# The chunked RWKV scan of a two-block network: matrices cleared once, the state scaled on ScalarE, the first level of the inverse finished on TensorE

## The chip, the cores and the metric

The kernel runs on one core of a Trainium2 chip. The metric is the device time of one execution in microseconds. The time before is a median of three runs.

## The reference, cut to what matters

The program is two transformer blocks of width 1024 over 512 tokens (256 of context, 256 latent). The change touches only the RWKV layer of the second block, whose recurrence runs over the tokens for 8 heads of width 64, once forwards and once backwards:

```
def step(S, inp):
    r_t, w_t, k_t, v_t, a_t, b_t = inp
    sa = jnp.einsum('bhij,bhj->bhi', S, a_t)
    S = (S * w_t[:, :, None, :] + sa[..., None] * b_t[:, :, None, :]
         + v_t[..., None] * k_t[:, :, None, :])
    return S, jnp.einsum('bhij,bhj->bhi', S, r_t)
```

The kernel does 128 tokens of two heads at a time. Inside such a chunk the recurrence becomes matrix products and one triangular inverse.

## The kernel before, in words

**Units.** `Rwkv` cuts the scan into 32 units: 4 chunks of 128 tokens, 4 pairs of heads (`j`), 2 directions (`d`). A unit owns one of `NS` = 4 sets of buffers, unit n that of n modulo 4. In the trace the buffers of set 0 are all called `rwa`; those of the others are `rwMM`, `rwXX`, `rwWU`, `rwT`, `rwXF`, `rwRA`, `rwEB` (set 3 keeps `T1` in `nv`).

**Order of the work.** `run` (line 2694) writes one instruction stream for each engine by hand. A unit starts every 5 rounds (`APART`), a round has 4 slots, and `to(r, slot)` says in which round and slot of the unit a piece is put. In one slot the oldest unit comes first. A unit takes 20 rounds on TensorE, so four units are under way and their pieces alternate on each engine; every engine works strictly in that order, and a piece that waits holds up all behind it on its engine. The rounds have no clock: they go as fast as the waits let them.

**One unit.** ScalarE makes decay factors (`sm`, `EI`, `EB`, lines 2935 to 2945). VectorE makes `RA` and `KB` (2991 to 2996). `mm_pe` forms the score matrices and `copy_predicated` (2984) writes their triangle into `MM`, which GpSimd cleared for that unit (3058). `MC` holds the two diagonal 64 x 64 blocks of each head. The inverse of (I - M) is then built in 7 levels, i = 0 to 6. At level i GpSimd masks `MC` into `ML` (3066); TensorE multiplies (`t`, 2839); ScalarE copies the product to `T1` (2958); TensorE multiplies again (`xx`, 2862 to 2865); VectorE adds the result to `XX` (3017). `XX` holds the inverse and its transpose. Level 0 differs: its `t` multiplies `ML` with the identity `IC` alone, and VectorE adds the identity twice to make both halves of `XX` (3006 and 3008). Level 5 writes its sum into the diagonal blocks of a 128 x 128 `XF` (3020 to 3025), and level 6 fills the one off-diagonal block. `wu0_pe` and `wu1` (2886) apply the inverse, `y` gives the output and the addition to the state. VectorE multiplies the state `ST` by a decay at round 3 (2999, "ts") and again at round 20 (3037, "end").

**TensorE's order in five rounds of the steady state**, with the unit's own round in brackets: y's first half (17), wu1 (18), xx of level 4 (13), t of level 2 (8), mm (3), t of level 5 (14), xx of level 2 (9), y's second half (19), xx of level 5 (15), t of level 3 (10), t of level 0 (5), kbt transposes (5), wu0 (16), t of level 6 (16), xx of level 3 (11), t of level 1 (6), xx of level 6 (17), t of level 4 (12), xx of level 1 (7), mm (2).

**Forms.** A product of 64 x 64 blocks uses one quarter of the array ("64\*64" in the trace: rows by columns), the score products half of the rows ("64\*128"), y's second half half of the columns ("128\*64"), the rest all of it ("128\*128"). Each fp32 matmul stands in the trace as two records.

Of the kernel before, what the change touches and what calls it, by code (L numbers as in the profile page):

```python
# [15 lines left out]
P = 128  # L16
# [2433 lines left out]
class Rwkv:  # L2450
# [18 lines left out]
    def late(self, st):  # L2469
# [7 lines left out]
        with ExitStack() as s1:  # L2477
# [7 lines left out]
        size = dict(EB=[P, 129], RA=[P, 256], KBt=[P, 2, P], MM=[P, 2, 512], WU=[P, 2, P], XF=[P, 2, P], XX=[P, 2, 2, 64],  # L2485
                    T1=[P, 2, 64], sm=[P, 3])
# [15 lines left out]
        self.IC = self.A[:, at + 384:at + 448]  # L2502
        self.todo = [(step, d, j) for step in range(4) for j in range(4) for d in range(2)]
# [109 lines left out]
    def act(self, e):  # L2613
# [20 lines left out]
        S.meet(e, a, "prep")  # L2634
        self.run(e, self.unit_act, self.close_act)
# [17 lines left out]
    def dve(self, e, beside, amid):  # L2653
# [18 lines left out]
        e.memset(self.ST[:, :, :, :], 0.0).then_inc(*v.up())  # L2672
# [3 lines left out]
    def pool(self, e):  # L2676
# [133 lines left out]
    def unit_pe(self, e, n, step, d, j, B):  # L2810
# [11 lines left out]
        for i, li in self.levels():  # L2822
# [9 lines left out]
            if i:  # L2832
                e.wait_ge(*S.dve.at(("x", n, i - 1)))
            if li:
                e.wait_ge(*S.pool.at(("ml", n, i)))
                e.wait_ge(*S.pool.at("compact"))
                for hh in range(2):
                    for b in both:
                        ins = e.matmul(ps[b, hh * 64:(hh + 1) * 64], ML[b, hh, :], XX[b, 0, hh, :] if i else self.IC[b, :], True, True)
# [12 lines left out]
            else:  # L2852
# [21 lines left out]
        e.wait_ge(*S.dve.at(("ts", n)))  # L2874
# [10 lines left out]
        for hh in range(2):  # L2885
            ins = e.matmul(ps[:, hh * 64:(hh + 1) * 64], XF[:, hh, :], WU[:, 0, hh * 64:(hh + 1) * 64], True, True)
# [23 lines left out]
    def wu0_pe(self, e, n, RA, MM, state, v):  # L2910
# [4 lines left out]
        e.wait_ge(*S.dve.at(("ts", n)))  # L2915
# [6 lines left out]
    def unit_act(self, e, n, step, d, j, B):  # L2922
# [4 lines left out]
        EB, EI, KBt, T1, WU, sm = (B[k] for k in ("EB", "EI", "KBt", "T1", "WU", "sm"))  # L2927
# [39 lines left out]
        g.banks.done(("wu1", n), a.now())  # L2967

    def unit_dve(self, e, n, step, d, j, B):
# [4 lines left out]
        EB, EI, RA, KB, MM, ML, XX, XF, sm = (B[k] for k in ("EB", "EI", "RA", "KB", "MM", "ML", "XX", "XF", "sm"))  # L2974
# [23 lines left out]
        yield from to(3, 2)  # L2998
# [3 lines left out]
        yield from to(5, 1)  # L3002
        one = mid(self.IC[:, :], 2, 64)
        e.wait_ge(*S.pool.at(("ml", n, 0)))
        e.wait_ge(*S.pe.at(("kbt", n)))
        e.tensor_tensor(XX[:, 1, :, :], ML[:, :, :], one, ADD).then_inc(*v.up())
        e.wait_ge(*S.pe.at(("t", n, 0)))
        e.tensor_tensor(XX[:, 0, :, :], two(g.banks.of(("lev", n, 0))[:, 0:128]), one, ADD).then_inc(*v.up(("x", n, 0)))
        g.banks.done(("lev", n, 0), v.now())
        for i, li in self.levels()[1:]:  # L3010
# [3 lines left out]
            e.wait_ge(*v.at(("x", n, i - 1)))  # L3014
            if li > 1:
                xx = XX[:, :, :, :].rearrange("p q h n -> p (q h n)")
                e.tensor_tensor(xx, xx, ps[:, 0:256], ADD).then_inc(*v.up(("x", n, i)))
            elif li:
                x0 = XX[:, 0, :, :].rearrange("p h n -> p (h n)")
                e.tensor_tensor(x0, x0, ps[:, 0:128], ADD).then_inc(*v.up())  # L3020
                e.wait_ge(*S.pool.at("compact"))
                for b in (slice(0, 64), slice(64, 128)):
                    e.tensor_tensor(XF[b, :, b], XX[b, 1, :, :], two(ps[b, 128:256]), ADD).then_inc(*v.up(("x", n, i)))
            else:
                e.tensor_copy(XF[src, :, dst], two(ps[src, 0:128])).then_inc(*v.up(("x", n, i)))
            g.banks.done(("xx", n, i), v.now())
        yield from to(20, 0)
        if step < 3:
            last = e0 + (P - 1 if d == 0 else 0)
            e.wait_ge(*S.pe.at(("st", n)))  # L3030
            e.wait_ge(*S.pe.at(("y", n)))
            e.wait_ge(*v.at(("ts", n)))
            for lo in (0, 64):
                q = slice(lo, lo + 64)
                e.tensor_tensor(state[q, q], state[q, q], g.banks.of(("y", n))[q, P + lo:P + lo + 64], ADD).then_inc(*v.up())
            e.wait_ge(*v.now())
# [1270 lines left out]
```

## Time and profile before

| what | value |
|---|---|
| median of 3 runs | 2501.73 us (2499.76 to 2503.27) |
| profiled execution, its own time | 2503.71 us |
| its span | 2501.9 us |
| granted TensorE clock over the span | 0.962 |
| TensorE matmul busy | 2294.3 us, 92%, 14854 records |
| VectorE busy | 1773.9 us, 71%, 3451 instructions |
| ScalarE busy | 1054.5 us, 42%, 2069 instructions |
| GpSimd busy | 339.2 us, 14%, 534 instructions |

The page gives busy time of each engine, which is an average over stages with different limits. The ends of matmuls are modelled, so that a group of matmuls counts as busy until its last result has come out, and a busy TensorE is not one at its peak. What counts for a stage is when the next group starts.

### The profile page before, as it was taken

To read this page: it belongs to the slowest core of one execution; us is meant where nothing else is said; L and a number is where in the kernel's file an instruction comes from. 1 tells how busy PE (TensorE), PEld (TensorE's weight loads), DVE (VectorE), ACT (ScalarE), POOL (GpSimd) and SP (SyncE) were. 2 spreads that over 40 slices of the span, in tenths; PEclk is the share of its full clock that TensorE was granted. 3 is DMA by queue.
4 is the path that set the end of the run, shared out by engine and by line. 5 is a ranking of instruction groups with operands and counts; after the bars stand their busy time and mean duration, and the time that the engine had idled before them with its cause. 6 is when DMAs were issued, how large, how long until landed. Compare 5 with 4: busy or idle time off the path is not lost.

```text
span 2501.9 us, 38518 instructions
## 1 busy us (share of the span) xinstructions
PE 2294.3 (92%) x14854; PEld 1692.6 (68%) x14854; DVE 1773.9 (71%) x3451; ACT 1054.5 (42%) x2069; POOL 339.2 (14%) x534
## 2 busy tenths in 40 slices
PE   6899999799989799989999899999899998998996
PEld 3678777454887689934454577775667775667775
DVE  5976786687747687824758677775688875748995
ACT  4222222233221434413134344442477773446884
POOL 0111110100000011000200233330112210002220
PEclk9999999899999899989998999999899999998998
DMA  8566663242326478712111000001389982126995
GB/s 333 203 210 210 202 210 135 105 143 76 118 68 222 146 263 272 242 42 67 42 42 35 18 3 3 3 2 35 115 309 345 333 297 106 51 82 214 343 337 193
DMA packets 114919, 386.46 MB, mean 154 GB/s; under 512 B 20144, under 2 KB 22320, under 8 KB 114480
## 3 DMA queue, kind: packets, MB, share of 16 engines
q1 hardware_dynamic: 76496, 275.81, 31.5%
q0 software_dynamic: 34848, 95.47, 11.5%
q10 hardware_dynamic: 3392, 12.72, 1.3%
q8 instruction: 118, 1.93, 0.3%
q14 instruction: 65, 0.53, 0.1%
HBM read 389.16 MB, written 26.21 MB: 166 GB/s over the span
## 4 chain that ended last, share of the span: by engine, by line
PE 40%; DVE 11%; DMA 8%; ACT 4%; issue 3%; POOL 1%; DVEq 0%; ACTq 0%; SPq 0%; POOLq 0%
PE ps L144 37%; DMA RG<-in_w 6%; DVE moe0wl L156 2%; PE ps L147 2%; DVE moe1wl L156 2%; DMA AR<-in_a 1%; DVE f2wl L156 1%; ACT moe0wh L153 1%; DVE acc L164 1%; DVE H L164 1%; ACT moe1wh L153 1%; DMA moe0back<-moe_outs 0%; DVE X L164 0%; POOL rwWU L156 0%; ACT H L153 0%
## 5 line engine op out<-in xcount | busy, mean ns | idle before, releaser
L144 PE MATMUL ps<-H,RG 128*128 128x256 f32 (+2 forms) x1088 | 357.2, 489 | 14.0 <-ACT H L153 14.0
L164 DVE SCALAR_TENSOR_TENSOR acc<-AR,cs,acc 128x512 f32<-128x512 f32 x420 | 295.3, 746 | 39.1 <-DMA AR<-in_a 36.9
L144 PEld LDWEIGHTS ps<-H,RG 128*128 128x128 f32 (+1 forms) x1088 | 204.7, 193 | 149.8 <-issue 132.6
L156 DVE TENSOR_TENSOR moe0wl<-RG,moe0wh 128x1024 fp32r<-128x1024 f32 x144 | 173.6, 1219 | 41.2 <-ACT moe0wh L153 36.4
L153 ACT ACTIVATE moe0wh<-RG 128x1024 fp32r<-128x1024 f32 x144 | 150.9, 1061 | 73.0 <-DMA RG<-in_w 43.1
L203 POOL DMA_DIRECT2D AR<-in_a x152 | 81.6, 537 | 682.9 <-DVE acc L164 584.8
L156 DVE TENSOR_TENSOR moe1wl<-RG,moe1wh 128x1024 fp32r<-128x1024 f32 x120 | 144.4, 1219 | 21.9 <-ACT moe1wh L153 19.1
L153 ACT ACTIVATE f1wh<-RG 128x1024 fp32r<-128x1024 f32 x66 | 69.8, 1062 | 203.2 <-PE ps L144 203.2
L144 PE MATMUL ps<-f1hh,f1wh 128*128 128x512 f32 x352 | 140.9, 400 | 4.6 <-DVE f1hl L156 4.6
L153 ACT ACTIVATE moe1wh<-RG 128x1024 fp32r<-128x1024 f32 x120 | 126.0, 1060 | 45.3 <-DMA RG<-in_w 29.0
L144 PE MATMUL ps<-f1hl,f1wh 128*128 128x512 f32 x352 | 138.9, 395 | 0.0
L144 PE MATMUL ps<-f1hh,f1wl 128*128 128x512 f32 x352 | 138.6, 394 | 0.0
L144 PE MATMUL ps<-f2hh,f2wh 128*128 128x256 f32 x352 | 103.6, 294 | 13.7 <-DVE f2wl L156 8.5
L156 DVE TENSOR_TENSOR f1wl<-RG,f1wh 128x1024 fp32r<-128x1024 f32 x66 | 80.4, 1220 | 32.7 <-ACT f1wh L153 32.6
L144 PE MATMUL ps<-f2hh,f2wl 128*128 128x256 f32 x352 | 101.5, 288 | 0.0
L144 PE MATMUL ps<-f2hl,f2wh 128*128 128x256 f32 x352 | 101.4, 288 | 0.0
L153 ACT ACTIVATE f2wh<-RG 128x1024 fp32r<-128x1024 f32 x66 | 69.0, 1056 | 46.0 <-PE ps L144 46.0
L156 DVE TENSOR_TENSOR f2wl<-RG,f2wh 128x1024 fp32r<-128x1024 f32 x66 | 80.3, 1220 | 10.9 <-ACT f2wh L153 9.7
L144 PE MATMUL ps<-moe0wh,moe0xh 128*128 128x512 f32 x184 | 78.4, 426 | 8.5 <-DVE moe0wl L156 8.5
L156 DVE TENSOR_TENSOR rwXX<-rwXX,ps 128x256 f32<-128x256 f32 (+1 forms) x120 | 47.2, 394 | 52.6 <-PE ps L144 51.6
L144 PE MATMUL ps<-rwa 64*64 64x64 f32 (+3 forms) x1228 | 76.9, 240 | 7.8 <-POOL rwa L156 4.7
L144 PEld LDWEIGHTS ps<-f1hh,f1wh 128*128 128x128 f32 x352 | 67.1, 191 | 24.1 <-DVE f1hl L156 5.8
(637 smaller groups left out, 5686.0 us busy)
## 6 DMA issues: line engine op xcount, KB each, us to landing
RG<-in_w SPq DMA_DIRECT2D x524, 512.0 KB, 4.9
AR<-in_a POOLq DMA_DIRECT2D x152, 512.0 KB, 3.8
moe0back<-moe_outs ACTq DMA_DIRECT2D x4, 1024.0 KB, 8.0
CT<-in_consts ACTq DMA_DIRECT2D x1, 2546.0 KB, 14.1
X<-in_x ACTq DMA_DIRECT2D x1, 2048.0 KB, 11.7
moe_rows<-moe0ht POOLq DMA_DIRECT2D x4, 512.0 KB, 5.3
moe1back<-moe_outs ACTq DMA_DIRECT2D x2, 1024.0 KB, 5.9
X<-in_ctx ACTq DMA_DIRECT2D x1, 1024.0 KB, 5.7
```

What stands on the lines that cost most here:

```text
L144: return Silent() if self.e is None else self.e.matmul(out, lhs, rhs, start=start, stop=stop, skip_group_check=True)
L147: return Silent() if self.e is None else self.e.transpose(out, x, ident)
L153: return Silent() if self.e is None else self.e.activation(out, x, f, **k)
L156: return Silent() if self.e is None else self.e.tensor_tensor(out, a, b, op)
L164: return Silent() if self.e is None else self.e.scalar_tensor_tensor(out=out, in0=a, scalar=s, in1=b, op0=op0, op1=op1)
L203: return Silent() if self.e is None else self.e.dma_start(out, src)
```

## The change

- `sm`, three factors of each unit, is computed for all units at once before the scan (6 activations).
- `MM` of the four sets is cleared once, ahead of the scan, and no longer for each unit.
- Both scalings of the state go from VectorE to ScalarE, at rounds 4.2 and 20.1.
- Level 0: TensorE adds the identity four times side by side (`quads`, 256 columns), `ML` by way of the identity (128 columns) and its transpose, all into one bank, and ScalarE copies the 256 columns to `XX`. VectorE's two additions go, and GpSimd's masks of the later levels no longer wait for `XX`.
- Level 5 is one addition of 256 columns on VectorE like the levels before it. `XF` shrinks to 64 columns a head; GpSimd copies `XX` into it at round 15.2.
- `wu1` becomes, for each of two heads, one 64\*64 product and one 128\*64 product in place of one 128\*128 product.
- ScalarE's `EB` of unit n waits for `out` of unit n - 4 in place of `end`.

```
@@ act, before the run
+        for d in range(2):
+            at = 63 if d == 0 else 64
+            mc = self.CU[d].rearrange("p j (c n) -> p j c n", n=P)[:, :, :, at]
+            e.activation(self.sm[:, d, 0, :, :], mc, ACT.Copy, scale=self.DECAY).then_inc(*a.up())
...
@@ pool, before the run
         for B in self.sets:
-            e.memset(B["XF"][:, :, :], 0.0).then_inc(*o.up("compact"))
+            e.memset(B["MM"][:, :, :], 0.0).then_inc(*o.up("zeros"))
@@ unit_pe, t of level i
             if i:
-                e.wait_ge(*S.dve.at(("x", n, i - 1)))
-            if li:
+                e.wait_ge(*(S.dve if i > 1 else S.act).at(("x", n, i - 1)))
+            if i == 0:
                 e.wait_ge(*S.pool.at(("ml", n, i)))
                 e.wait_ge(*S.pool.at("compact"))
+                quads = lambda b, c0, c1: ps[b, c0 * 64:c1 * 64].rearrange("p (h n) -> p h n", n=64)
+                for b in both:
+                    e.matmul(quads(b, 0, 4), self.IC[b, :], mid(self.IC[b, :], 4, 64), True, False)
+                for b in both:
+                    e.matmul(quads(b, 2, 4), self.IC[b, :], ML[b, :, :], False, True)
                 for hh in range(2):
                     for b in both:
-                        ins = e.matmul(ps[b, hh * 64:(hh + 1) * 64], ML[b, hh, :], XX[b, 0, hh, :] if i else self.IC[b, :], True, True)
+                        ins = e.matmul(ps[b, hh * 64:(hh + 1) * 64], ML[b, hh, :], self.IC[b, :], False, True)
...
@@ unit_pe, wu1
         for hh in range(2):
-            ins = e.matmul(ps[:, hh * 64:(hh + 1) * 64], XF[:, hh, :], WU[:, 0, hh * 64:(hh + 1) * 64], True, True)
+            cols = slice(hh * 64, (hh + 1) * 64)
+            e.matmul(ps[src, cols], XX[src, 1, hh, :], WU[src, 0, cols], True, True)
+            ins = e.matmul(ps[dst, cols], XF[:, hh, :], WU[:, 0, cols], True, True)
@@ unit_act
-        e.activation(sm[:, 0:1], mc, ACT.Copy, scale=self.DECAY).then_inc(*a.up())
-        e.activation(sm[:, 2:3], mc, ACT.Copy, scale=-self.DECAY).then_inc(*a.up())
-        e.activation(sm[:, 1:2], mc, ACT.Exp, scale=-self.DECAY).then_inc(*a.up())
-        e.wait_ge(*a.now())
+        e.wait_ge(*a.at("sm"))
...
-            e.wait_ge(*S.dve.at(("end", n - self.NS)))
+            e.wait_ge(*S.dve.at(("out", n - self.NS)))
+            e.wait_ge(*a.at(("end", n - self.NS)))
...
+        yield from to(4, 2)
+        e.wait_ge(*(a.at(("end", n - 8)) if step else S.dve.at("state")))
+        e.activation(state, state, ACT.Copy, scale=sm[:, 1:2]).then_inc(*a.up(("ts", n)))
         yield from to(5, 2)
         e.wait_ge(*S.pe.at(("kbt", n)))
+        e.activation(B["XX"].rearrange("p q h n -> p (q h n)"), g.banks.of(("lev", n, 0))[:, 0:256], ACT.Copy).then_inc(*a.up(("x", n, 0)))
+        g.banks.done(("lev", n, 0), a.now())
...
+        yield from to(20, 1)
+        if step < 3:
+            last = e0 + (P - 1 if d == 0 else 0)
+            e.wait_ge(*S.dve.at(("added", n)))
+            e.activation(state, state, ACT.Copy, scale=EB[:, last:last + 1]).then_inc(*a.up(("end", n)))
@@ unit_dve
-        e.tensor_scalar(state, state, sm[:, 1:2], None, MUL).then_inc(*v.up(("ts", n)))
...
-        e.tensor_tensor(XX[:, 1, :, :], ML[:, :, :], one, ADD).then_inc(*v.up())
-        e.tensor_tensor(XX[:, 0, :, :], two(g.banks.of(("lev", n, 0))[:, 0:128]), one, ADD).then_inc(*v.up(("x", n, 0)))
...
-            if li > 1:
+            if li:
                 xx = XX[:, :, :, :].rearrange("p q h n -> p (q h n)")
                 e.tensor_tensor(xx, xx, ps[:, 0:256], ADD).then_inc(*v.up(("x", n, i)))
...
-                e.tensor_copy(XF[src, :, dst], two(ps[src, 0:128])).then_inc(*v.up(("x", n, i)))
+                e.wait_ge(*S.pool.at(("xf", n)))
+                e.tensor_copy(XF[src, :, :], two(ps[src, 0:128])).then_inc(*v.up(("x", n, i)))
...
-            e.tensor_scalar(state, state, EB[:, last:last + 1], None, MUL).then_inc(*v.up())
@@ unit_pool
-        yield from to(1, 1)
-        if n >= self.NS:
-            e.wait_ge(*S.pe.at(("y", n - self.NS)))
-        e.memset(MM[:, :, :], 0.0).then_inc(*o.up(("mz", n)))
...
-                e.wait_ge(*S.dve.at(("x", n, 0)))
...
+        yield from to(15, 2)
+        if n >= self.NS:
+            e.wait_ge(*S.pe.at(("wu1", n - self.NS)))
+        e.wait_ge(*S.dve.at(("x", n, len(LEVELS) - 2)))
+        e.tensor_copy(XF[:, :, :], XX[:, 1, :, :]).then_inc(*o.up(("xf", n)))
```

## Rows read from the trace of the kernel before

**Rows 1.** Stretch, length, busy of PE, PEld, DVE, ACT, POOL; clock, DMA share, GB/s.
```profile
1425.00:1685.00 260.00, 246.72 (x4571) 202.44 (x4566) 190.72 (x614) 114.04 (x459) 94.41 (x190) 1.00 0.01 3
```

**Rows 2.** Chain of waits from 1535 to 1560 us: start, duration, what.
```profile
1539.09 7.57 PE ps L144 x142
...
1548.12 0.46 POOL rwa L156
...
1548.71 7.57 PE ps L144 x142
```

**Rows 3.** Timeline of TensorE, 1541 to 1551 us: start, duration, engine, line, operation.
```profile
1541.15 0.49 PE L144 MATMUL ps<-rwRA,rwst 128*128 128x128 f32 x2
...
1541.70 0.56 PE L144 MATMUL ps<-rwWU,rwXF 128*128 128x64 f32 x4
1542.19 0.45 PE L144 MATMUL ps<-rwXX,rwT 64*64 64x64 f32 x8
1542.47 0.40 PE L144 MATMUL ps<-rwT,rwXX 64*64 64x64 f32 x8
1542.70 0.40 PE L144 MATMUL ps<-rwXX,rwWU 64*64 64x64 f32 x8
1543.03 0.70 PE L144 MATMUL ps<-rwa 64*128 64x256 f32 x4
1543.66 0.45 PE L144 MATMUL ps<-rwXX,rwWU 64*64 64x64 f32 x8
...
1545.20 0.39 PE L144 MATMUL ps<-rwMM,rwvk 128*64 128x128 f32 x4
1545.52 0.45 PE L144 MATMUL ps<-rwXX,rwT 64*64 64x64 f32 x8
...
1546.27 0.40 PE L144 MATMUL ps<-rwa 64*64 64x64 f32 x8
...
1547.88 0.40 PE L144 MATMUL ps<-nv,rwXX 64*64 64x64 f32 x8
...
1549.53 0.68 PE L144 MATMUL ps<-rwa 64*64 64x64 f32 x16
1550.14 0.70 PE L144 MATMUL ps<-rwRA,rwXX 64*128 64x256 f32 x4
1550.77 0.49 PE L144 MATMUL ps<-rwRA,rwst 128*128 128x128 f32 x2
```

**Rows 4.** Timeline of TensorE, 1691 to 1692 us.
```profile
1691.03 0.40 PE L144 MATMUL ps<-rwT,rwXX 64*64 64x64 f32 x8
1691.36 0.44 PE L144 MATMUL ps<-rwa 128*64 128x128 f32 x4
```

**Rows 5.** Timeline of VectorE, 1541 to 1551 us.
```profile
1547.68 0.29 DVE L156 TENSOR_TENSOR rwa<-ps,rwa 128x128 f32<-128x128 f32 x1
...
1549.46 0.27 DVE L156 TENSOR_TENSOR rwXX<-rwbb,rwT 128x128 f32<-128x128 f32 x1
```

**Rows 6.** Timeline of ScalarE, 1541 to 1551 us.
```profile
1547.07 0.39 ACT L153 ACTIVATE rwa<-ps 128x256 f32<-128x256 f32 x1 [0.31 <-PE ps L147]
1547.35 0.39 ACT L153 ACTIVATE rwEB<-H,rwsm 128x128 f32<-128x128 f32 x1
...
1549.20 0.28 ACT L153 ACTIVATE rwa<-ps 128x128 f32<-128x128 f32 x1 [0.56 <-PE ps L144]
```

**Rows 7.** Groups of GpSimd's instructions, 1396 to 1715 us.
```profile
L182 POOL MEMSET rwMM<- 128x1024 f32 x23 | 21.9, 952 | 0.0
```

**Rows 8.** Timeline at the scan's start: the first clearing, the first mask.
```profile
1373.62 0.95 POOL L182 MEMSET rwa<- 128x1024 f32 x1
...
1382.66 0.77 DVE L176 COPY_PREDICATED rwa<-CT,ps 128x256 f32<-128x256 uint32 x2
```

**Rows 9.** All instructions on the state: ns min/median/max, first and last start.
```profile
L161 DVE TENSOR_SCALAR rwst<-rwst,rwsm x24: 279/476/480, 1398.7 to 1690.1; 128x128 f32<-128x128 f32 x24
```

**Rows 10.** Timeline of the scan's last units, 1690 to 1765 us.
```profile
1696.67 0.45 PE L144 MATMUL ps<-rwXX,rwT 64*64 64x64 f32 x8 [1.17 <-DVE rwk L156]
```

More of the change, by code:

```diff
@@ L2484, in late @@
         self.ST = g.sb(st, "rwst", [P, 2, 4, P])
-        size = dict(EB=[P, 129], RA=[P, 256], KBt=[P, 2, P], MM=[P, 2, 512], WU=[P, 2, P], XF=[P, 2, P], XX=[P, 2, 2, 64],
-                    T1=[P, 2, 64], sm=[P, 3])
+        size = dict(EB=[P, 129], RA=[P, 256], KBt=[P, 2, P], MM=[P, 2, 512], WU=[P, 2, P], XF=[P, 2, 64], XX=[P, 2, 2, 64],
+                    T1=[P, 2, 64])
         self.sets, at = [{}], 0
@@ L2671, in dve @@
         S.meet(e, v, "prep")
-        e.memset(self.ST[:, :, :, :], 0.0).then_inc(*v.up())
+        e.memset(self.ST[:, :, :, :], 0.0).then_inc(*v.up("state"))
         self.run(e, self.unit_dve, self.close_dve, amid)
@@ L2832, in unit_pe @@
             if i:
-                e.wait_ge(*S.dve.at(("x", n, i - 1)))
-            if li:
+                e.wait_ge(*(S.dve if i > 1 else S.act).at(("x", n, i - 1)))
+            if i == 0:
                 e.wait_ge(*S.pool.at(("ml", n, i)))
                 e.wait_ge(*S.pool.at("compact"))
+                quads = lambda b, c0, c1: ps[b, c0 * 64:c1 * 64].rearrange("p (h n) -> p h n", n=64)
[3 more added lines that the diff above has]
+                    e.matmul(quads(b, 2, 4), self.IC[b, :], ML[b, :, :], False, True)
                 for hh in range(2):
                     for b in both:
-                        ins = e.matmul(ps[b, hh * 64:(hh + 1) * 64], ML[b, hh, :], XX[b, 0, hh, :] if i else self.IC[b, :], True, True)
+                        ins = e.matmul(ps[b, hh * 64:(hh + 1) * 64], ML[b, hh, :], self.IC[b, :], False, True)
+            elif li:
+                e.wait_ge(*S.pool.at(("ml", n, i)))
+                for hh in range(2):
+                    for b in both:
+                        ins = e.matmul(ps[b, hh * 64:(hh + 1) * 64], ML[b, hh, :], XX[b, 0, hh, :], True, True)
             else:
@@ L2926, in unit_act @@
         mc = cu[:, 63:64] if d == 0 else cu[:, 64:65]
-        EB, EI, KBt, T1, WU, sm = (B[k] for k in ("EB", "EI", "KBt", "T1", "WU", "sm"))
+        EB, EI, KBt, T1, WU = (B[k] for k in ("EB", "EI", "KBt", "T1", "WU"))
+        sm = self.sm[:, d, :, j, ch]
+        state = self.ST[:, d, j, :]
         src, dst = self.halves(d)
@@ L2967, in unit_act @@
         g.banks.done(("wu1", n), a.now())
+        yield from to(20, 1)
[3 more added lines that the diff above has]
+            e.activation(state, state, ACT.Copy, scale=EB[:, last:last + 1]).then_inc(*a.up(("end", n)))
+        else:
+            a.note(("end", n))
     def unit_dve(self, e, n, step, d, j, B):
@@ L2973, in unit_dve @@
         mc = cu[:, 63:64] if d == 0 else cu[:, 64:65]
-        EB, EI, RA, KB, MM, ML, XX, XF, sm = (B[k] for k in ("EB", "EI", "RA", "KB", "MM", "ML", "XX", "XF", "sm"))
+        EB, EI, RA, KB, MM, ML, XX, XF = (B[k] for k in ("EB", "EI", "RA", "KB", "MM", "ML", "XX", "XF"))
         src, dst = self.halves(d)
@@ L3013, in unit_dve @@
             e.wait_ge(*S.pe.at(("x", n, i)))
-            e.wait_ge(*v.at(("x", n, i - 1)))
-            if li > 1:
+            e.wait_ge(*(v if i > 1 else S.act).at(("x", n, i - 1)))
+            if li:
                 xx = XX[:, :, :, :].rearrange("p q h n -> p (q h n)")
                 e.tensor_tensor(xx, xx, ps[:, 0:256], ADD).then_inc(*v.up(("x", n, i)))
[L3018 to L3023, printed above, removed]
-            else:
-                e.tensor_copy(XF[src, :, dst], two(ps[src, 0:128])).then_inc(*v.up(("x", n, i)))
+            else:
+                e.wait_ge(*S.pool.at(("xf", n)))
+                e.tensor_copy(XF[src, :, :], two(ps[src, 0:128])).then_inc(*v.up(("x", n, i)))
             g.banks.done(("xx", n, i), v.now())
@@ L3028, in unit_dve @@
         if step < 3:
-            last = e0 + (P - 1 if d == 0 else 0)
             e.wait_ge(*S.pe.at(("st", n)))
             e.wait_ge(*S.pe.at(("y", n)))
-            e.wait_ge(*v.at(("ts", n)))
+            e.wait_ge(*S.act.at(("ts", n)))
             for lo in (0, 64):
                 q = slice(lo, lo + 64)
-                e.tensor_tensor(state[q, q], state[q, q], g.banks.of(("y", n))[q, P + lo:P + lo + 64], ADD).then_inc(*v.up())
-            e.wait_ge(*v.now())
-            e.tensor_scalar(state, state, EB[:, last:last + 1], None, MUL).then_inc(*v.up())
-            v.note(("end", n))
+                e.tensor_tensor(state[q, q], state[q, q], g.banks.of(("y", n))[q, P + lo:P + lo + 64], ADD).then_inc(*v.up(("added", n)))
             yield from to(21, 0)
@@ L3047, in unit_dve @@
         g.banks.done(("y", n), v.now())
-        if step == 3:
-            v.note(("end", n))
     def unit_pool(self, e, n, step, d, j, B):
         g, o, S = self.g, self.S.pool, self.S
-        MM, MC, ML = B["MM"], B["MC"], B["ML"]
+        MC, ML, XX, XF = (B[k] for k in ("MC", "ML", "XX", "XF"))
         to = self.clock()
-        yield from to(1, 1)
-        if n >= self.NS:
-            e.wait_ge(*S.pe.at(("y", n - self.NS)))
-        e.memset(MM[:, :, :], 0.0).then_inc(*o.up(("mz", n)))
         for i, li in self.levels()[:-1]:
```

21 lines of the change are left out of this document (8 added, 13 removed).

## The prediction

> **What bounds the kernel now.** Only the scan changes, so I read the stage first: the windows view says that between 1425 and 1685 us TensorE counts as busy for 246.72 of 260 us at the full granted clock, VectorE for 190.72, ScalarE for 114.04 and GpSimd for 94.41, with hardly any DMA [rows 1]. TensorE is the engine to look at. Its busy time includes the wait for last results, so the next view is the chain of waits, which repeats: 7.57 us of TensorE, some transposes and products, then one piece of GpSimd, then TensorE again, from 1539.09 to 1548.71, a period of 9.62 us for a unit [rows 2]. The timeline gives the same, 1541.15 to 1550.77 [rows 3]. So 32 units take some 308 us, and a change of 0.1 us in a period is worth 3 us.
>
> Inside the period I compare the start of each group with the start of the next. Groups of four 64\*64 products follow each other at 0.23 us (1542.47, 1542.70). Three things are dearer:
>
> *A change of form.* From 64\*64 to 64\*128 the step is 0.33 (1542.70 to 1543.03), from 128\*64 to 64\*64 0.32 (1545.20 to 1545.52; without the change 0.22), from 64\*64 to 128\*64 0.33 [rows 3, 4]. So a change costs 0.10, and the first group behind it takes 0.28 instead of 0.23 (1542.19 to 1542.47), 0.05 more.
>
> *The one real wait.* The last group of level 3 starts at 1547.88 and gives the array free at 1548.11; level 1's `t` starts at 1548.71 [rows 2, 3]. It waits for GpSimd's mask, which ran from 1548.12 to 1548.58, which waited for VectorE's second addition of level 0, 1547.68 to 1547.97 [rows 2, 5]. That is 0.60 us a unit in which TensorE has nothing.
>
> *A short wait behind it.* Level 1's copy on ScalarE runs from 1549.20 to 1549.48 and level 1's `xx` starts at 1549.53 [rows 3, 6].
>
> **The change part by part.**
>
> *Clearing once.* It removes one 0.95 us memset a unit [rows 7]. GpSimd does it behind its masks in time of its own, so nothing on the path goes. The four clearings ahead of the scan take 3.8 us; the first clearing was at 1373.62 and the first mask at 1382.66 [rows 8], 5 us to spare. Zero. If that cover were gone it would be 3.8 us once.
>
> *`sm` once, state on ScalarE.* VectorE loses 0.48 us a unit for "ts" [rows 9] and some 0.3 to 0.4 for "end"; ScalarE gets two activations of at most 0.39 each, by its nearest row [rows 6], and loses the three small ones. In ScalarE's order "ts" stands behind level 5's copy and "end" ahead of level 3's. "end" waits for VectorE's addition to the state, and behind it in the queue is only the copy for level 3's `xx`, which TensorE reaches more than a microsecond later. The state is next read eight units on. Zero; exposed it would be up to 0.8 a unit. The new wait of `EB` for `out` is met early, because `out` follows level 5's addition on VectorE once level 0 has left that engine.
>
> *Level 0 on TensorE.* It adds per half 256 columns and 128 columns. A group of two pairs of 64 columns takes 0.23, so 384 columns of a pair take 0.69 by that row; by the `mm` group (256 columns, 0.63 from 1543.03 to 1543.66, less 0.10 for the next change and up to 0.10 of slow start) 0.64 [rows 3]. I take 0.66. In exchange level 1's `t` no longer waits for two VectorE additions and then for GpSimd. Does the wait of 0.60 go? Level 0 would start at 1546.27 as now and end 0.66 later. GpSimd then needs only TensorE's result and is done near 1547.8. ScalarE copies the 256 columns once the transposes are out: now it starts its next copy at 1547.07, so then at 1547.73, and is through at 1548.12 [rows 6]. TensorE, pushed back by 0.66, is free at 1548.11 + 0.66 = 1548.77. Both operands are there. So `t` starts at 1548.77 instead of 1548.71: the added work fills the old wait and **nothing is won**, +0.06 in 29 units = +1.7 us. Bounds: +0.04 to +0.09, and +0.66 if the wait stays.
>
> *What follows on ScalarE.* Between the transposes and level 1's `xx` stand, in order, the new copy, `KBt`, `EB`, its edge column, two copies (level 6, `wu0`) and level 1's copy. Neighbours start 0.28 apart (1547.07, 1547.35) [rows 6], so from 1547.73 the seventh starts near 1549.3, not 1549.20. `RA` and `KB` on VectorE come after `EB`; now `KB` ends at 1549.73 and `mm` starts at 1550.14 [rows 3, 5], 0.4 of slack, while VectorE's chain moves by about 0.6 and loses some of its own work. Together 0 to +0.25 a unit; I take +0.10 in 29 units, **+2.9 us**.
>
> *Level 5 and `XF`.* VectorE's three additions become one, GpSimd gets a copy of about the length of a mask, 0.46 [rows 2], behind level 1's mask and ahead of level 4's mask. It delays that mask to about 1548.7, before TensorE wants it at 1549.0. Zero.
>
> *`wu1`.* Now: one 128\*128 group between 128\*128 work and 64\*64 work, 1541.70 to 1542.19, 0.49 with one change at its end [rows 3]. Then: 64\*64, 128\*64, 64\*64, 128\*64, and 64\*64 behind. If each change is paid, the first costs 0.10, and each of the four products takes 0.11 for its two records, 0.05 for the slow start and 0.10 for the next change: 0.10 + 4 x 0.26 = 1.14, so 0.65 more a unit. TensorE has no wait in the stretch from `wu1` to level 0 that could take it up: 32 x 0.65 = **+20.8 us**. The other bound: the 64\*64 product writes one half of the columns and the 128\*64 product the other, so the two could run side by side; then the eight records go in pairs, 0.10 + 0.05 + 4 x 0.06 + 0.10 = 0.49, as now: 0. No row shows two forms in different columns next to each other, so the rows allow 0 to 20.8; every change of form that the timeline shows, between groups that do share columns, has been paid, and I take the upper end.
>
> The Trainium skill ("TensorEngine Tiling (Array Packing)", Key Properties) says that changing the tiling mode, and not just the tile, drains TensorE; by that rule `wu1` costs the upper end. The same list says that different tiles run in parallel, which by itself would give the lower end.
>
> *VectorE's relief at the two ends.* VectorE loses about 1.8 us a unit. In the steady state that frees nothing beyond the wait counted above. In the first and last units VectorE also carries other work and TensorE waits for it, 1.17 us in one case [rows 10]; I count two such waits at each end, halved: -4 us, bounds 0 and -8.
>
> **The sum.** +20.8 + 1.7 + 2.9 - 4 = +21.4 us. Made against the profiled execution's own 2503.7 us this gives 2525; the median of the runs lies 2.0 below that execution, so I predict **2523 us**.
>
> **The rivals.**
>
> *Side by side (not slower).* If the two forms of `wu1` overlap, that term is 0 and the rest is +0.6, or -3 without ScalarE's delay: 2499 to 2503, at most 2495 with all of the relief. For it: the columns are disjoint and the 64\*64 groups on different quarters do overlap (four products in 0.23). Against: the form itself is what every step of the timeline pays for. It decides where a change inside `wu1` costs less than about 0.03. Chance 0.13.
>
> *ScalarE becomes the bound.* If its seven pieces follow each other at their full lengths (0.39 and 0.28) and not at 0.28, level 1's copy ends 0.4 to 0.5 late and every unit loses 0.4 in place of 0.1: +9 us on top, 2532. For it: the chain has no slack left. Against: the two neighbours that start 0.28 apart while lasting 0.39. Chance 0.09.
>
> *The wait stays.* If the level 0 copy comes late, behind "end" for instance, the 0.66 is paid in full: 29 x 0.6 on top, 2540. The slack I find is 0.6 us. Chance 0.03.
>
> The forecast itself has 0.75. Its own range, by the bounds of the terms (20.8 less a tenth for rounding and for last units that wait anyway; 1.2 to 2.6; 0 to 7; 0 to -8), is 2511 to 2533.
>
> **How the numbers follow.** The range that leaves out no more than 2 in 10 is the forecast's with ScalarE's case, **2510 to 2537**; it leaves out the side-by-side case. About 0.2%, 5 us, is what a measurement of this kernel can tell from no change. Slower by more than that: 0.75 + 0.09 + 0.03, less a little for a forecast that is nearly all taken back at the ends: 0.86. The side-by-side case lies mostly within 5 us: same 0.09, faster 0.05.
>
> **What would show it.** Right: `wu1` as four groups that alternate between 64\*64 and 128\*64, each some 0.26 after the last, 1.1 us from its start to level 4's `xx`; no piece of GpSimd in the chain of waits and no idle TensorE ahead of level 1's `t`; a period of 10.3 to 10.5 us; 12 more TensorE records a unit (384); VectorE's busy time down by some 55 us without use. Wrong: `wu1` at 0.5 us (side by side), a chain that goes through ScalarE (its case), or a period still ending on GpSimd (the wait stays). A time below 2507 would refute the main step.

## The result and the profile after

The changed kernel takes 2542.18 us (median of 4 runs, 2540.61 to 2544.97) against 2500.74 for the kernel before in the same session: a ratio of 1.0163, 95% interval 1.0150 to 1.0176, or +41.4 us. The forecast was 2523 (+21.4) with a range of 2510 to 2537: the right sign, half the size, and the measured time lies above the range.

The profiled execution took 2542.08 us with a span of 2540.0. Two lengths taken from the traces are used for every kernel below. The **period** is the median distance, over the 32 units, from the start of one unit's kbt transposes (line 147) to the next. The **scan** runs from VectorE's clearing of the state to the first product with the output weights. Before: period 9.623, scan 350.8 (1369.98 to 1720.77). After: 10.876 and 385.7 (1366.91 to 1752.59). So a unit has become 1.25 us longer and the scan 34.9. What precedes the scan is 3.1 us shorter and what follows it 6.3 longer. Both lie within the scatter of single executions: over the profiled executions of all 14 kernels below, the stretch ahead of the scan took 1359.8 to 1370.7 us and the one behind it, the same code in all, 779.4 to 791.4, in no order that follows the kernels.

The window of the steady state, columns as in [rows 1]:

```profile
1425.00:1685.00 260.00, 250.55 (x4362) 201.85 (x4362) 134.89 (x406) 109.99 (x407) 70.06 (x168) 1.00 0.01 2
```

In the window VectorE's busy time is 55.8 us lower, partly because it holds 24 units instead of 27; over the whole execution the page has 1730.0 against 1773.9, 43.9 less where the prediction had some 55. TensorE is still the busy one, at the same clock, with 384 more records on the page (15238), as forecast. In the steady state relieving VectorE bought nothing. The chain of waits (start, duration, what; `issue` is time in which the engine waited for nothing that the profile shows) shows why the busy time is the wrong place to look:

```profile
1550.26 1.27 PE ps L144 x26
...
1551.55 0.04 DVE rwXX L156
1551.58 0.30 issue
1551.88 0.54 DVE rwa L164
1552.43 0.20 DVE rwa L156
...
1552.66 0.29 DVE rwXF L167
...
1552.98 0.30 DVE rwa L156
...
1553.33 7.43 PE ps L144 x118
```

GpSimd has left the chain [rows 2]; in its place stands a run of VectorE: level 3's addition, the two halves of `RA`, level 6's copy into `XF`, the first half of `KB`, and only then the score product `mm` at 1553.33. TensorE's timeline of the next unit shows where each part of the 1.25 us lies (a bracket at a row's end gives the engine's idle time ahead of it and what ended that):

```profile
1559.71 1.05 PE L144 MATMUL ps<-rwa 64*64 64x256 f32 x16
1560.70 0.44 PE L147 MATMUL ps<-CT,rwa 128*128 128x128 f32 x2
...
1561.97 0.40 PE L144 MATMUL ps<-nv,rwXX 64*64 64x64 f32 x8
1562.21 0.40 PE L144 MATMUL ps<-rwa 64*64 64x64 f32 x8
1562.56 0.44 PE L144 MATMUL ps<-rwXX,rwT 64*64 64x64 f32 x4
1562.90 0.45 PE L144 MATMUL ps<-rwXX,rwWU 64*64 64x64 f32 x8
1563.18 0.64 PE L144 MATMUL ps<-rwa 64*64 64x64 f32 x16
1564.23 0.70 PE L144 MATMUL ps<-rwRA,rwXX 64*128 64x256 f32 x4 [0.41 <-DVE rwXX L156]
...
1565.18 0.39 PE L144 MATMUL ps<-rwvk,rwKBt 128*128 128x128 f32 x2
1565.50 0.33 PE L144 MATMUL ps<-rwWU,rwXX 64*64 64x64 f32 x2
1565.76 0.33 PE L144 MATMUL ps<-rwWU,rwXF 128*64 128x64 f32 x2
1566.01 0.33 PE L144 MATMUL ps<-rwWU,rwXX 64*64 64x64 f32 x2
1566.27 0.33 PE L144 MATMUL ps<-rwWU,rwXF 128*64 128x64 f32 x2
1566.53 0.45 PE L144 MATMUL ps<-rwXX,nv 64*64 64x64 f32 x8
```

Read start to start:

- **`wu1`** (1565.50 to 1566.53): four groups 0.25 to 0.26 apart, 1.03 in all where one group took 0.49 [rows 3], plus 0.10 more in the step that leads to it (0.32 from 1565.18; without a change of form 0.22): +0.63.
- **Level 0** (1559.71 to 1560.70): 0.99, of which its last 64\*64 group with the change of form behind it is the old 0.33: +0.66.
- **The old wait** ahead of level 1's `t`: the last group of level 3 starts at 1561.97, `t` at 1562.21, 0.24 later. Before it was 0.83 [rows 2, 3]: -0.60.
- **From level 1's `t` to `mm`**: 1562.21 to 1564.23, 2.02 (2.00 a unit earlier, 1551.33 to 1553.33). Before, 1548.71 to 1550.14, 1.43 [rows 2, 3]: +0.57 to +0.59. The row of `mm` shows 0.41 of idle array for VectorE; most of the rest lies ahead of level 4's `t` at 1562.90.

VectorE, GpSimd and ScalarE in the same stretch, one fence each:

```profile
1562.42 0.42 DVE L156 TENSOR_TENSOR rwXX<-rwXX,ps 128x256 f32<-128x256 f32 x1 [1.99 <-PE ps L144]
1562.76 0.55 DVE L164 SCALAR_TENSOR_TENSOR rwRA<-rwkk,rwEB 128x128 f32<-128x128 f32 x1
1563.23 0.28 DVE L156 TENSOR_TENSOR rwRA<-abr,rwEB 128x128 f32<-128x128 f32 x1
1563.43 0.27 DVE L167 COPY rwXF<-ps 64x128 f32<-64x128 f32 x1
1563.63 0.54 DVE L156 TENSOR_TENSOR rwXX<-rwbb,rwT 128x128 f32<-128x128 f32 x1
```

```profile
1562.70 0.46 POOL L156 TENSOR_TENSOR rwa<-rwa 128x128 f32<-128x128 f32 x1 [0.74 <-PE ps L144]
1563.44 0.59 POOL L156 TENSOR_TENSOR rwWU<-rwWU,nv 128x128 f32<-128x128 f32 x1 [0.28 <-PE ps L144]
```

```profile
1562.01 0.20 ACT L153 ACTIVATE rwEB<-H 128x1 f32<-128x1 f32 x1
...
1562.70 0.27 ACT L153 ACTIVATE rwa<-ps 128x128 f32<-128x128 f32 x1
```

VectorE is idle for 1.99 us and then has five pieces in a row. The first waits for TensorE's level 3; so does level 4's `t`, which reads its sum and starts at 1562.90, after the addition's end at 1562.84. `RA` and `KB` wait for nothing of the sort, since `EB` was ready at 1562.21: they merely stand behind the addition in VectorE's order. ScalarE's seven pieces are through at 1562.97, and level 1's `xx` follows level 4's `t` at 0.28, with no wait for them.

### The profile page after: what moved, and what is told of

Read it like the earlier page. It is cut to its first block, busy times and chain, and to the rows that moved or that the text cites. A ratio compares the mean times of both kernels' runs of the same rounds, so it can differ in the third digit from the quotient of the medians.

```text
span 2540.0 us, 39064 instructions
## 1 busy us (share of the span) xinstructions
PE 2338.9 (92%) x15238; PEld 1720.2 (68%) x15238; DVE 1730.0 (68%) x3267; ACT 1064.0 (42%) x2067; POOL 322.4 (13%) x534
## 4 chain that ended last, share of the span: by engine, by line
PE 39%; DVE 13%; DMA 8%; ACT 4%; issue 3%; POOL 0%; DVEq 0%; ACTq 0%; SPq 0%; POOLq 0%
PE ps L144 37%; DMA RG<-in_w 5%; PE ps L147 2%; DVE moe0wl L156 2%; DMA AR<-in_a 2%; DVE moe1wl L156 2%; DVE f2wl L156 1%; DVE acc L164 1%; ACT moe0wh L153 1%; DVE H L164 1%; ACT moe1wh L153 1%; DMA moe0back<-moe_outs 0%; DVE rwXX L156 0%; DVE rwRA L164 0%; ACT gqaas L153 0%
## 5 line engine op out<-in xcount | busy, mean ns | idle before, releaser
L156 DVE TENSOR_TENSOR rwXX<-rwXX,ps 128x256 f32<-128x256 f32 x120 | 50.4, 420 | 112.1 <-PE ps L144 110.3
L144 PE MATMUL ps<-rwa 64*64 64x64 f32 (+6 forms) x1420 | 98.4, 251 | 5.5 <-DVE rwa L156 4.9
```

The costliest lines, as they stand in the source:

```text
L144: return Silent() if self.e is None else self.e.matmul(out, lhs, rhs, start=start, stop=stop, skip_group_check=True)
L156: return Silent() if self.e is None else self.e.tensor_tensor(out, a, b, op)
```

## The experiments

The theory: most of the loss is two separate things, the changes of form in `wu1` and a wait at `mm` for VectorE that the old wait for GpSimd had covered. Rivals: contention by the rest of the change (clearing, factors, the state on ScalarE), ScalarE's chain, or parts that are only dear together.

| kernel | median us | period | scan | ratio to before, 95% interval |
|---|---|---|---|---|
| before | | 9.623 | 350.8 | |
| after | 2542.18 | 10.876 | 385.7 | 1.0163 [1.0150, 1.0176] |
| 1 before, new `wu1` alone | 2521.10 | 10.256 | 372.9 | 1.0067 [1.0051, 1.0084] |
| 2 before, new level 0 alone | 2519.05 | 10.243 | 367.1 | 1.0045 [1.0026, 1.0063] |
| 3 before, clearing, factors and state alone | 2503.89 | 9.586 | 350.3 | 0.9994 [0.9978, 1.0011] |
| 4 after, `RA` and `KB` early | 2520.54 | 10.410 | 367.3 | 1.0063 [1.0042, 1.0083] |
| 5 after, old `wu1` | 2513.26 | 10.245 | 364.2 | 1.0036 [1.0018, 1.0053] |
| 6 after, old level 0 | 2521.87 | 10.230 | 369.9 | 1.0081 [1.0054, 1.0108] |
| 7 is 4 and 5 | 2501.26 | 9.778 | 350.2 | 0.9991 [0.9973, 1.0010] |
| 8 is 7 with the old level 0 | 2507.88 | 9.887 | 354.0 | 1.0017 [1.0001, 1.0033] |
| 9 before, earlier mask | 2499.24 | 9.639 | 345.8 | 0.9977 [0.9957, 0.9997] |
| 10 is 9 with `RA` and `KB` early | 2506.76 | 9.779 | 352.6 | 1.0007 [0.9987, 1.0028] |
| 11 is 8 with `XF` copied later | 2494.92 | 9.556 | 344.1 | 0.9974 [0.9954, 0.9993] |
| 12 is 11 with `RA` and `KB` split | 2479.97 | 9.124 | 331.8 | 0.9918 [0.9903, 0.9933] |

Each ratio is to the kernel before in the same session, where its median lay between 2500.74 and 2504.65 us. Period and scan are those of one profiled execution. The periods of 9 alternate between 9.30 and 9.64, so that their median says less there than their mean, 9.47. The change of level 5 and `XF` was not tried by itself.

**1. The new `wu1` alone.**

```
-            ins = e.matmul(ps[:, hh * 64:(hh + 1) * 64], XF[:, hh, :], WU[:, 0, hh * 64:(hh + 1) * 64], True, True)
+            cols = slice(hh * 64, (hh + 1) * 64)
+            e.matmul(ps[src, cols], XF[src, hh, src], WU[src, 0, cols], True, True)
+            ins = e.matmul(ps[dst, cols], XF[:, hh, dst], WU[:, 0, cols], True, True)
```

> The kernel before with the new wu1 alone (XF as before; per head one 64*64 product and one 128*64 product). Theory 'every change of form is paid, also between products in different columns': four more changes and slow starts, 0.62 to 0.65 us a unit in 32 units, +18 to +21 us, 2519 to 2522. Rival 'side by side': 0 within 2 us.

+0.633 a unit, +22.1 in the scan. TensorE's timeline, and then the chain of waits, which still has the mask of GpSimd in every unit:

```profile
1541.23 1.10 PE L144 MATMUL ps<-rwWU,rwXF 64*64 64x64 f32 x8
1542.26 0.45 PE L144 MATMUL ps<-rwXX,rwT 64*64 64x64 f32 x8
```

```profile
1538.53 8.20 PE ps L144 x146
...
1548.19 0.47 POOL rwa L156
...
1548.79 8.21 PE ps L144 x146
```

The eight records take 1.03 instead of 0.49, the step that leads to them is 0.09 longer, and nothing else in the period moves. The rival, side by side, falls.

**2. The new level 0 alone.** TensorE's and ScalarE's part of level 0 as in the change, VectorE's two additions out, the later masks without their wait; `wu1`, clearing, factors and state as before.

```
-        e.tensor_tensor(XX[:, 1, :, :], ML[:, :, :], one, ADD).then_inc(*v.up())
...
-        e.tensor_tensor(XX[:, 0, :, :], two(g.banks.of(("lev", n, 0))[:, 0:128]), one, ADD).then_inc(*v.up(("x", n, 0)))
...
+                    e.matmul(quads(b, 0, 4), self.IC[b, :], mid(self.IC[b, :], 4, 64), True, False)
...
+        e.activation(B["XX"].rearrange("p q h n -> p (q h n)"), g.banks.of(("lev", n, 0))[:, 0:256], ACT.Copy).then_inc(*a.up(("x", n, 0)))
```

> The kernel before with level 0 on TensorE and ScalarE alone (the identity products, one copy of 256 columns, later masks no longer wait for VectorE). Theory 'the old wait was cover': TensorE gets 0.65 us more a unit and loses the wait of 0.60, but the chain from level 3's second product over VectorE (addition, RA twice, XF, KB) to the score product comes out of its cover and adds 0.4 to 0.6: +12 to +19 us, 2513 to 2520. Rival, the account of the prediction (a delay of 0.1 a unit): +5 us, 2505. If the added work simply fills the wait: 0 to +2 us.

+0.620 a unit and +16.3 in the scan, as the theory of the cover has it and not the prediction's +0.1 a unit; the two periods' excesses add up to the 1.253 of the whole change (0.633 + 0.620). Level 1's `t` starts at 1547.02 and `mm` 2.00 later, as in the changed kernel:

```profile
1547.02 0.40 PE L144 MATMUL ps<-rwXX,rwWU 64*64 64x64 f32 x8
...
1549.02 0.70 PE L144 MATMUL ps<-rwa 64*128 64x256 f32 x4 [0.40 <-DVE rwa L156]
```

This kernel's ScalarE doesn't have the state's scalings, and the wait is the same: they are not its cause.

**3. Clearing, factors and state alone.** `MM` cleared once, `sm` once, the state on ScalarE; neither `wu1` nor a level is touched.

```
-        e.memset(MM[:, :, :], 0.0).then_inc(*o.up(("mz", n)))
...
-        e.tensor_scalar(state, state, sm[:, 1:2], None, MUL).then_inc(*v.up(("ts", n)))
...
+        e.activation(state, state, ACT.Copy, scale=sm[:, 1:2]).then_inc(*a.up(("ts", n)))
```

> The kernel before with what touches neither the level 0 nor wu1: MM cleared once, the three factors made once, both scalings of the state on ScalarE. Theory 'off the path': 0 to -3 us (level 5's addition may start up to 0.1 us earlier a unit), 2498 to 2501. Rival 'VectorE's load counts': VectorE loses 0.8 us a unit ahead of the additions for which TensorE waits 0.60, so up to -0.3 a unit, -8 to -10 us.

-0.04 a unit, -0.5 in the scan: no difference that these runs can tell. It is a sum of two effects. With the clearing gone, `RA` falls from 464 to 306 ns, but a mask instead of the clearing now stands beside `KB`, which rises from 302 to 438 ns (means of the groups between 1425 and 1685 us), and in most units `mm` starts 0.05 behind `KB`.

**4. `RA` and `KB` early.** In the changed kernel VectorE makes `RA` and the first half of `KB` ahead of level 3's addition instead of behind it; `EB` moves ahead for that and waits for the `RA` of the unit four before.

```
@@ unit_act
-        yield from to(1, 0)
+        yield from to(0, 1)
-            e.wait_ge(*S.dve.at(("out", n - self.NS)))
+            e.wait_ge(*S.dve.at(("ra", n - self.NS)))
@@ unit_dve
-        yield from to(1, 3)
+        yield from to(1, 0)
...
-        yield from to(2, 1)
```

> The changed kernel with EB on ScalarE put ahead of the wait for the transposes (waiting for the last reader of EB, not for out), and RA and the first KB on VectorE put ahead of level 3's addition, into VectorE's idle time. Theory 'the score product waits for VectorE's chain': the wait of 0.46 us a unit goes, -12 to -16 us against the changed kernel, 2526 to 2530; level 4's first product still waits for level 3's addition. Rival 'ScalarE's seven pieces bound the stretch': the stretch from level 1's first product to the score product shrinks by less than 0.2, -6 us at most, and the chain runs through ScalarE's copy for level 1.

-0.466 a unit, and the whole run came out lower than expected, 2520.54. The rival of ScalarE's seven pieces falls. The chain of waits is now TensorE alone:

```profile
1548.67 10.04 PE ps L144 x180
1558.71 0.37 PE ps L147 x2
```

From level 1's `t` (1549.75) to `mm` (1551.28) it is 1.53, 0.10 above before. So 0.47 of the 0.57 was the order on VectorE, and the 0.10 left lies at level 4's `t`, which starts 0.69 after level 1's `t` as in the changed kernel, just behind the addition's end (1550.38 to 1550.44).

**5 and 6. One part of the change undone.** In 5 `wu1` is one 128\*128 product again, `XF` is 128 wide, and GpSimd fills its two blocks with two copies, each behind a wait for the piece before. In 6 VectorE's two additions are back, and GpSimd's mask of level 1 waits for the first of them only.

```
@@ 5
-            e.matmul(ps[src, cols], XX[src, 1, hh, :], WU[src, 0, cols], True, True)
-            ins = e.matmul(ps[dst, cols], XF[:, hh, :], WU[:, 0, cols], True, True)
+            ins = e.matmul(ps[:, hh * 64:(hh + 1) * 64], XF[:, hh, :], WU[:, 0, hh * 64:(hh + 1) * 64], True, True)
@@ 6
+        e.tensor_tensor(XX[:, 1, :, :], ML[:, :, :], one, ADD).then_inc(*v.up(("xi", n)))
...
+                e.wait_ge(*S.dve.at(("xi", n)))
```

> The changed kernel with wu1 of before: one 128*128 product a head from a block-diagonal XF of 128 columns, whose blocks GpSimd copies (two copies a unit, each waiting for the piece ahead of it). Theory 'every change of form is paid': the period falls by 0.63 us, from 10.88 to 10.25, the scan by 19 to 22 us, the time to 2520 to 2523. Rival 'the costs hide each other' (the wait for VectorE's chain grows when TensorE gets faster): less than 0.3 a unit, 2533 or more.

> The changed kernel with level 0 as before (TensorE multiplies once, VectorE adds the identity twice), but with GpSimd's next mask waiting for the first of the two additions alone, the one that reads the mask. Theory: the 0.65 us of added products goes, the old wait of 0.60 does not come back, because VectorE starts its additions earlier than before and the mask no longer waits for both; the wait of the score product for VectorE's chain stays, as it hangs on level 3: period 10.2 to 10.4, 2520 to 2527. Rival 'the added products only fill a wait': the period stays within 0.1 of 10.88, 2539 to 2543.

-0.631 and -0.646 a unit. The price of `wu1` is the same with the new level 0 in place or not (0.633 alone); that of level 0 is near (0.620 alone), though the level 0 of 6 also has the earlier mask. The whole time of 5, 2513.26, is below the 2520 expected, while its period and scan are as expected. In the chain of waits of 6 every second unit goes from VectorE's two additions by way of its addition for the output (line 156, `rwk`) and ScalarE's `EB` to `RA`: with level 0 back on VectorE, the new wait of `EB` for `out` is no longer met early.

**7. Two fixes together** (the edits of 4 and 5).

> The changed kernel with wu1 of before and with EB, RA and the first KB early. If the two terms are independent: period 10.88 - 0.63 - 0.47 = 9.78, scan 347 to 350 us, time 2501 to 2506, the same as the kernel before. If one hides behind the other: a period of 10.0 or more, 2510 or more.

Measured period 9.778: 10.876 - 0.466 - 0.631 = 9.779, so the two are independent. The period is still 0.155 above that of before, the 0.10 at level 4's `t` and the 0.06 by which level 0 is longer than the wait it fills; scan and time are those of before, because the scan's ends are shorter. Level 0 on TensorE, with the wait that it uncovered out of the way, wins nothing.

**8. All three parts** (7 with 6).

> The changed kernel with wu1 of before, EB, RA and KB early, and level 0 back on VectorE with the mask waiting for the first addition alone; what stays of the change is the clearing once, the factors once, the state on ScalarE and level 5 as one addition. Theory 'the waits were the gain': TensorE's own work of 8.85 us a unit plus 0.2 to 0.4 for level 4's wait for level 3's addition: period 9.0 to 9.3, 2484 to 2492, faster than the kernel before by 10 to 18 us. Rival 'the wait of level 1 comes back': period 9.5 or more, 2498 or more.

A miss: 9.887 in place of 9.0 to 9.3. GpSimd's timeline and TensorE's show a new wait:

```profile
1549.29 0.79 POOL L167 COPY rwXF<-rwXX 64x128 f32<-64x128 f32 x2
```

```profile
1550.76 0.45 PE L144 MATMUL ps<-rwa 64*64 64x64 f32 x8 [0.74 <-POOL rwa L156]
```

The two copies with their waits take 0.79 on GpSimd and stood ahead of level 4's mask, which TensorE was now early enough to want.

**9 and 10. The kernel before with an earlier mask.** GpSimd's mask of level 1 waits for VectorE's first addition instead of the second; 10 adds the move of 4.

```
-        e.tensor_tensor(XX[:, 1, :, :], ML[:, :, :], one, ADD).then_inc(*v.up())
+        e.tensor_tensor(XX[:, 1, :, :], ML[:, :, :], one, ADD).then_inc(*v.up(("xi", n)))
...
-                e.wait_ge(*S.dve.at(("x", n, 0)))
+                e.wait_ge(*S.dve.at(("xi", n)))
```

> The kernel before with one wait changed: GpSimd's mask of level 1 waits for VectorE's first addition of level 0, which reads the old mask, and not for the second. Theory 'one wait covers the next': level 1's first product could start 0.36 us earlier (GpSimd at 1547.75 instead of 1548.12); KB's slack of 0.4 ahead of the score product is just used up; period 9.25 to 9.35, scan 340 to 343 us, -8 to -11 us. Rival 'the next wait takes all of it': a period above 9.5, 0 to -3 us.

> The same with EB, RA and the first KB early. Theory: the score product no longer waits for VectorE, and RA and KB in front of level 3's addition may delay that by up to 0.3 us: period 9.1 to 9.4, scan 335 to 343 us. If early RA and KB only push level 3's addition and with it level 4's product: no better than the one without.

9 missed, between its theory and its rival; 10 went the other way that its expectation names. In 9 the wait for the mask halves, and in every second unit `mm` then waits for `KB` on VectorE: two periods took 18.94 (1541.26 to 1560.20 in the chain) against 19.25. In 10 the moved pieces stand ahead of level 3's addition, and level 4's `t` waits for that. VectorE and TensorE:

```profile
1547.36 0.59 DVE L164 SCALAR_TENSOR_TENSOR rwRA<-rwkk,rwEB 128x128 f32<-128x128 f32 x1
1547.87 0.28 DVE L156 TENSOR_TENSOR rwRA<-abr,rwEB 128x128 f32<-128x128 f32 x1
1548.07 0.28 DVE L156 TENSOR_TENSOR rwXX<-rwbb,rwT 128x128 f32<-128x128 f32 x1
1548.27 0.41 DVE L156 TENSOR_TENSOR rwXX<-rwXX,ps 128x256 f32<-128x256 f32 x1
```

```profile
1548.74 0.45 PE L144 MATMUL ps<-rwXX,rwWU 64*64 64x64 f32 x8 [0.74 <-POOL rwMM L182]
```

The row names GpSimd's clearing, which ended at nearly the same time as the addition (1548.69 and 1548.68); by the code the product reads only the addition's sum and an older mask.

**11. `XF` copied behind level 4's mask** (8 with the copies at round 16.2 instead of 15.2).

> The kernel of the last mixed run with GpSimd's two copies into XF put behind level 4's mask instead of ahead of it. In that run level 4's first product waited 0.74 us for GpSimd, whose two copies took 0.8. Theory: period 9.0 to 9.2, scan 328 to 335 us, 12 to 20 us below the kernel before. Rival 'level 3's addition is the next bound': period 9.4 to 9.6, scan 340 or more.

Faster than before by 0.3%, and short of the expectation: 9.556, as its rival had it. As in 10, the addition stood behind `RA` and `KB`; it started at 1544.39 and level 4's `t` at 1544.86.

**12. `RA` and `KB` split around the addition.**

```
         e.scalar_tensor_tensor(RA[:, 0:P], self.KKn[:, j, cc], -1.0, EB[:, 1 - e0:1 - e0 + P], MUL, MUL).then_inc(*v.up())
+        yield from to(1, 3)
         e.tensor_tensor(RA[:, P:2 * P], self.R[:, j, cc], EB[:, e0:e0 + P], MUL).then_inc(*v.up(("ra", n)))
```

> The run before it with RA's second half and KB's first half on VectorE put behind level 3's addition instead of ahead of it (RA's first half and EB stay early). In that run level 3's addition started at 1544.39 behind RA (0.31), RA's second half (0.54) and KB (0.28), although TensorE's last product for it had begun near 1543.5, and TensorE's level 4 then stood idle for 0.41 until 1544.86. My theory (VectorE's queue at this place is the last bound): the addition starts near 1544.0, the wait of 0.41 goes, the score product near 1545.3 to 1545.4 still finds KB ready, period 9.55 less 0.35 to 0.45 = 9.1 to 9.2, scan near 330, whole run 2479 to 2486. Rival A: the score product now waits for KB instead, as in the changed kernel: period stays at 9.5. Rival B: what holds level 4's product is GpSimd's mask (started 1543.62, 0.51 long) and not the addition: it ends at 1544.13, so the gain would stop near 0.3.

2479.97 us (2474.05 to 2485.80) against 2501.50, period 9.124. The chain of waits has no other engine in it:

```profile
1536.07 8.76 PE ps L144 x167
1544.82 0.37 PE ps L147 x2
1545.19 8.76 PE ps L144 x168
```

This version is faster than both kernels, by 0.8% against before. It keeps the clearing once, the factors once, the state on ScalarE and level 5 as one addition, with the old `wu1` and the old level 0 behind an earlier mask. Experiment 3 showed that the first three win nothing by themselves. In 10, which lacks them, a scaling of the state on VectorE (line 161) stands in the chain of waits in every period; in 12 VectorE has no such piece. That this is what gave the order its room is argued: no run has the order of 12 without the kept parts.

## Why the prediction was wrong

**The step that failed is "What follows on ScalarE": 0 to +0.25 a unit, taken as +0.10 (+2.9 us in 29 units); it measured +0.57 (some +16.5).** ScalarE had no part in it: what came out was VectorE's chain to `KB`. The step had three faults.

*The slack was counted against a wait that the step before had just used up.* In the kernel before, `mm` starts 2.26 after the last group of level 3 (1547.88 to 1550.14), of which 0.60 is the wait for GpSimd's mask. VectorE's pieces from level 3's addition to `KB` end 1.85 after the same group (1549.73) and fit under that. With level 0 in place the whole of level 3 comes 0.66 later, and so does VectorE's chain, which starts from it; but TensorE, no longer waiting, would be at `mm` after 1.66. With 0.06 for the hand-over that is 0.25, the prediction's upper end. It took less because VectorE "loses some of its own work"; the work it loses stands ahead of the addition, where VectorE is now idle for 1.99 us, and shortens nothing.

*The slack was read in one unit, and every second unit has less.* The two directions alternate, and in the units of one of them the copy into `XF` and `KB` each start 0.31 to 0.33 after the piece before them and not 0.20 to 0.21. The unit before the one that the prediction read, VectorE and TensorE in the kernel before:

```profile
1540.07 0.29 DVE L156 TENSOR_TENSOR rwa<-rwbb,rwa 128x128 f32<-128x128 f32 x1
```

```profile
1540.52 0.70 PE L144 MATMUL ps<-rwa 64*128 64x256 f32 x4
```

There `KB` ends at 1540.36, only 0.16 ahead of `mm`, and 2.11 after level 3's last group (1538.25). The same sum gives 0.51 for it, so the trace of before gave 0.38 on average, for 0.10 forecast.

*The chain also became longer.* In the unit shown above it ends 2.20 after that group (1561.97 to 1564.17), 0.35 more: `RA` takes 0.55 and `KB` 0.54 where the prediction carried over their old lengths (`RA` 0.46, `KB` 0.27 [rows 5]). Both run beside a mask of GpSimd. In the unit before it `KB` takes 0.29 as it did, only `RA` is longer (0.54), and the chain ends 2.17 after the group (1551.10 to 1553.27), 0.06 more. On average that is 0.20, and 0.38 and 0.20 make the 0.57 to 0.59. The groups of `RA` between 1425 and 1685 us, for before, after, experiment 3 and experiment 9 (busy, mean ns of one):

```profile
L164 DVE SCALAR_TENSOR_TENSOR rwRA<-rwkk,rwEB 128x128 f32<-128x128 f32 x21 | 9.7, 464 | 0.0
```

```profile
L164 DVE SCALAR_TENSOR_TENSOR rwRA<-rwkk,rwEB 128x128 f32<-128x128 f32 x18 | 9.5, 529 | 0.0
```

```profile
L164 DVE SCALAR_TENSOR_TENSOR rwRA<-rwkk,rwEB 128x128 f32<-128x128 f32 x21 | 6.4, 306 | 0.0
```

```profile
L164 DVE SCALAR_TENSOR_TENSOR rwRA<-rwkk,rwEB 128x128 f32<-128x128 f32 x21 | 6.2, 297 | 0.0
```

The length goes with what GpSimd does beside it. Experiment 9 changes only what a mask waits for; with it `RA` runs beside the clearing and takes 0.28 to 0.29 in 26 of the window's 27 units, and 0.54 in the one that still has a mask beside it. The order on VectorE is shown as the larger cause (experiments 2, 4 and 7).

The other steps, in the prediction's order:

- *Clearing, factors and state: zero.* Held (experiment 3), with some luck: `RA` shorter and `KB` longer happened to cancel. The three were tried together only.
- *Level 0 fills the old wait.* Held: +0.66 against -0.60, GpSimd gone from the chain.
- *ScalarE.* In the changed kernel it is in no part of the chain shown; the rival in which it becomes the bound fell, and so did the one in which the old wait stays. Of the chains read here, its `EB` stands only in that of 6.
- *Level 5 and `XF`: zero.* Held in the changed kernel by its trace: TensorE wants level 4's mask 0.94 after that is done (1561.96 to 1562.90). In experiment 8, with two copies in place of one, the same place cost 0.74.
- *`wu1`: +20.8.* Held: 0.63 a unit, +22.1 alone in the scan. The side-by-side rival fell: a 64\*64 and a 128\*64 product whose columns are disjoint pay every change of form too. The Trainium skill ("TensorEngine Tiling (Array Packing)", Key Properties) says that changing the mode drains TensorE, and the trace agrees: 0.25 to 0.26 from one such product to the next.
- *VectorE's relief at the ends: -4.* About right by subtraction, not shown alone: 32 units at 0.633 and 29 at 0.620 make 38.2, the scan grew by 34.9, so -3.3 is left. The first of the 31 distances between units is 9.38 in place of 10.96. It is so in experiment 2 too, and not in 3 (10.87), so it is level 0's additions and not the state's scalings whose going gives the relief.

The forecast's sum was +21.4, the scan grew by 34.9: the 13.5 between them is the failed step, 29 x 0.47 = 13.6; the small misses of the other terms cancel. The scans of the parts alone add up to 22.1 + 16.3 - 0.5 = 37.9. Of the 41.4 of the whole run the remaining 6.5 lie outside the scan: 3.2 in the scatter of the two profiled executions there, and the rest because the profiled execution of before lay 3 us above its median. The forecast's own range was also added up wrongly: its bounds give 2514 to 2532, not 2511 to 2533.

## What to carry to other kernels

A wait on the busiest engine covers every shorter chain that starts ahead of it, so before work is put into the wait, each of these chains is measured from where it starts, not from the wait's end, and in every kind of unit. The order of the pieces on an engine is then the first thing to try, each time with the chain of that kernel in view: three pieces put ahead of one addition were worth 0.47 us a unit in the changed kernel and cost some 0.3 in 10, and putting two of them back behind it was worth 0.43 in 12, while the 44 us of work taken from VectorE won nothing in the steady state. Work moved away pays only where it changes who is waited for last.

## What was not expected of the hardware

`RA`'s two halves and `KB`'s first half are VectorE instructions on 128 x 128 elements. Over all 14 traces, between 1425 and 1685 us, they took 0.27 to 0.30 us where GpSimd did nothing beside them or cleared `MM`, and up to 0.61 where one of its masks ran beside them (`RA` 0.55 at 1562.76 beside the mask from 1562.70). In the kernel before, `KB` ran in 0.27 [rows 5] while GpSimd was clearing `MM` (1548.92 to 1549.87). The Trainium skill ("SBUF — State Buffer", Who interferes with whom) says that a VectorE instruction with two inputs in SBUF contends with a GpSimd instruction that reads SBUF and not with one that only writes; the traces agree with it. So an engine that is off the path, and 27% busy in the window, lengthened the path by the place of its masks.

The prices of the parts added up to within 0.01 us a period where TensorE or one VectorE chain was the bound (1 and 2 against the whole; 4 and 5 against 7), and not at all where another chain was close behind (8, 9 and 10).
